# State-space stage of a hybrid decoder step: four instead of eight quads of value pages weighed ahead of the output tiles

**Profile.** The page is one execution under the profiler, slowest core; times in us unless marked ns, Lnnn a source line. Parts: engine busy times, 40 slices in busy tenths (PEclk is TensorE's granted clock), DMA queues, the critical chain, the costliest instruction groups (busy, mean ns, idle before and its releaser), DMA issues. The chain is left out here.

```text
span 2765.6 us, 46151 instructions
## 1 busy us (share of the span) xinstructions
PE 2583.4 (93%) x15791; PEld 2096.5 (76%) x15791; DVE 2024.7 (73%) x2889; ACT 856.1 (31%) x1564; POOL 486.1 (18%) x644
## 2 busy tenths in 40 slices
PE   6798999999999999997869889998979999999998
PEld 4367766676766667885645789885979999999998
DVE  7659989899989976787874472645477777777777
ACT  4431212211121214008952640423242222222225
POOL 1021244544444451220113000010000000000000
PEclk7899999999999999999999999999989999999999
DMA  9966699989889985543449631136111111111211
GB/s 354 353 221 207 218 320 323 326 312 324 307 301 320 325 282 167 147 128 74 123 184 328 207 126 31 47 122 221 39 31 57 51 46 46 46 46 46 60 46 77
DMA packets 347974, 483.07 MB, mean 175 GB/s; under 512 B 31848, under 2 KB 229349, under 8 KB 345870
## 3 DMA queue, kind: packets, MB, share of 16 engines
q1 hardware_dynamic: 304886, 338.15, 36.7%
q0 software_dynamic: 42496, 142.33, 14.8%
q10 hardware_dynamic: 408, 0.31, 0.0%
HBM read 455.97 MB, written 24.72 MB: 174 GB/s over the span
## 5 line engine op out<-in xcount | busy, mean ns | idle before, releaser
L636 DVE TENSOR_TENSOR ffn_kt<-ffn_kt,ffn_q 128x1024 f32<-128x1024 f32 x224 | 317.4, 1417 | 37.1 <-DMA ffn_kt<-in_cache_k_dram 36.9
L121 PE MATMUL banks<-ffn_ghi,whi 128*128 128x344 f32 (+1 forms) x880 | 317.9, 361 | 21.1 <-DVE xT L2324 10.6
L89 ACT ACTIVATE whi<-raw 128x1024 fp32r<-128x1024 f32 (+1 forms) x113 | 116.9, 1040 | 656.7 <-PE banks L123 592.4
L123 PE MATMUL banks<-ffn_ghi,wlo 128*128 128x344 f32 (+1 forms) x880 | 309.4, 352 | 0.0
L122 PE MATMUL banks<-ffn_glo,whi 128*128 128x344 f32 (+1 forms) x880 | 308.4, 350 | 0.0
L121 PE MATMUL banks<-a_hhi,whi 128*128 128x512 f32 x704 | 287.4, 408 | 4.4 <-DVE xT L1854 3.0
L122 PE MATMUL banks<-a_hlo,whi 128*128 128x512 f32 x704 | 278.6, 396 | 0.0
L123 PE MATMUL banks<-a_hhi,wlo 128*128 128x512 f32 x704 | 278.6, 396 | 0.0
L641 DVE TENSOR_REDUCE ffn_z<-ffn_kt 128x16 f32<-128x1024 f32 x224 | 272.6, 1217 | 5.7
L623 POOL DMA_DIRECT2D ffn_vt<-in_cache_v_dram x384 | 207.3, 541 | 255.4 <-issue 253.4
L121 PEld LDWEIGHTS banks<-ffn_ghi,whi 128*128 128x128 f32 x880 | 166.0, 189 | 72.4 <-issue 25.3
(11 more groups left out here) (515 smaller groups left out, 5917.5 us busy)
## 6 DMA issues: line engine op xcount, KB each, us to landing
ffn_kt<-in_cache_k_dram SPq DMA_DIRECT2D x448, 256.0 KB, 4.5
ffn_vt<-in_cache_v_dram POOLq DMA_DIRECT2D x384, 256.0 KB, 5.2
raw<-in_w_ffn_gate_dram SPq DMA_DIRECT2D x44, 512.0 KB, 4.9
raw<-in_w_ffn_up_dram SPq DMA_DIRECT2D x44, 512.0 KB, 5.1
raw<-in_w_ffn_down_dram SPq DMA_DIRECT2D x44, 512.0 KB, 4.5
last_kt<-in_cache_k_dram POOLq DMA_DIRECT2D x64, 256.0 KB, 3.1
s_vt<-in_cache_v_dram SPq DMA_DIRECT2D x64, 256.0 KB, 6.0
s_vt<-in_cache_v_dram POOLq DMA_DIRECT2D x64, 256.0 KB, 5.8
```

Of the source, the lines that this page charges most:

```text
L89: act.activation(self.k.whi[(c + self.first) % W_RING][:, 0:self.width], self.slots[s][:, 0:self.width], ACT.Copy).then_inc(self.hi_done, 1)
L121: pe.matmul(out, whi, rhi, start=first, stop=False)
L123: return pe.matmul(out, wlo, rhi, start=False, stop=last)
L636: v.tensor_tensor(keys, keys, q, ALU.mult).then_inc(self.k_times_q, 1)
```

**Timings so far.**

| | before |
|---|---|
| median of 3 runs | 2768.19 us (2767.69 to 2768.8) |
| profiled execution, its own time | 2767.19 us |
| span of the profile | 2765.6 us |
| TensorE (PE) busy | 2583.4 us (93%) |
| VectorE (DVE) busy | 2024.7 us (73%) |
| ScalarE (ACT) busy | 856.1 us (31%) |
| mean rate of the DMA | 175 GB/s |

**Reference program.**

```python
# samples: past values under stick-breaking weights; pages of 128 tokens, found by page_table
w = sb_weights(z, q_pos, k_pos)
o = einsum('bhqk,bkhd->bqhd', w[..., :past], v_past) + einsum(..., w[..., past:], v_new)

# state-space model: s_t = A s_(t-1) + B u_t (complex, diagonal), then
y = einsum('blgp,gcp->blgc', s_re, c_re) - einsum('blgp,gcp->blgc', s_im, c_im)
g = gelu(y + d_skip * u)
out = g * sigmoid(g @ w_glu + b_glu)
```

**Change tried.** The call ahead of the outputs weighs 4 quads instead of 8. The calls behind it stay as they are, and each takes the next quad that is left:

| place in TensorE's order | quads before | quads after |
|---|---|---|
| ahead of the outputs | 8 | 4 |
| behind each of y tiles 0 to 3 (two each) | 8 | 8 |
| ahead of the transposed final states | 1 | 1 |
| behind each of y tiles 4 to 7 (one each) | 4 | 4 |
| behind each of the 8 ysample tiles (one each) | 8 | 8 |
| ahead of turns 0 to 7 (one each while any is left) | 3 | 7 |

```diff
                 def weigh(count):
                     for _ in range(count):
                         n = next(quads_of_values, None)
                         if n is not None:
                             late_v.weigh(pe, n)
-                weigh(8)
+                weigh(4)
                 pe.wait_ge(q["v"], self.ssm_early)
                 pe.wait_ge(q["toep_in"], 16)
                 pe.wait_ge(q["ck_in"], 32)
```

**Predicted.** TensorE and the page loads were taken to bound the stage by turns. Copies hidden between quads save 3.2 us before glu, passed on whole: 2768.2 - 3.2 = 2765.0 us, with 2761.0 to 2769.0 holding it 8 times in 10.

**Effect.** New time over old: 1.0016, so close to no change.

The changed kernel takes 2773.51 us against 2768.62 us for the kernel before (medians of 20 runs each); the ratio is 1.0016, with a 95% interval of 1.0010 to 1.0022. By the ratio it is slower by about 4.4 us (the medians differ by 4.9 us), where 3.2 us less were forecast.

The account below looks back on a forecast made before the run.

Parts of the forecast that it names:

- the forecast gain of 3.2 us: On the way to glu: with copies hidden between quads, whi starts at about 1536.3, not 1539.46; stages behind shift by 3.2 us.
- the outputs start when toep lands: Ahead of the outputs: they start at about 1447.8 instead of waiting for a page, so TensorE resumes some 2 us sooner.
- the last quad at about 1536 us: At the stage's end: page loads at about 380 GB/s and the later ring release put it there, against 1535.1 before.
- the price of the first tile: At the first output tile: its length, during which page loads could starve, was taken as about 4 us.
- the copies of the turns hide between the quads: Behind the last quad: copies of turns 2 to 5, 3.89 us before, hide between quads now reaching up to turn 6.
- every saving pass on unchanged: Behind the turns: the stages from glu on shift by as much as is saved before them, 3.2 us.
- The strongest way to the other side: Page loads starved behind the first tile never catch up; last quad near 1543, whi 3.5 us later, kernel 2771.7 us.

**Why the prediction was wrong.**

The forecast was 2765.0 us, 3.2 us less than before; measured were 4.4 us more. In the words used here, a quad is four pages of past values and the products that weigh them, a tile is one of the outputs of the state-space model, and a turn is the transpose of one of its results. The main cause is TensorE's granted clock behind an idle gap. Ahead of the outputs TensorE waits 12.8 us for a load (toep), and its clock is at 0.50 (1.2 GHz) when it resumes. The kernel before resumed with quads of value pages, and the clock was back some 3.7 us later, ahead of the first output tile. The changed kernel resumes with the output tile, and the clock stays at 0.50 for 11.0 us, over the tile (7.46 us in place of 4.2) and two quads (3.57 us in place of 1.92). With the gap filled by throwaway products, so that the clock stayed at 1.00, the changed kernel was 0.08% faster than the one before (ratio 0.9992, 0.9983 to 1.0001) in place of 0.16% slower, and its stage 7.67 us shorter than without the fill. The kernel before gained 0.09% from such a fill (0.9991, 0.9982 to 1.0001), so at full clock the two are alike in time, and the loss is gone; the forecast gain of 3.2 us is neither shown nor excluded by the times there, though in the profiles the filled stage was 2.57 us shorter with four quads ahead than with eight. With no work added, only two quads weighed ahead of the first tile instead of behind it, no loss was measurable either (ratio 1.0003, 0.9995 to 1.0012), and the stage was 3.85 us shorter than the changed kernel's. The fill moves the eighth tile's end by 6.60 us in the changed kernel and by nothing in the one before (85.99 us behind the stage's start against 85.94), which is why the cost belongs to the change.

The Trainium skill, "TensorE: Matmul & The Clock Gate", in "What's actually happening", says that TensorE's clock is at half by default and that activity releases it; the trace agrees in part, with 0.50 behind 12.78 us without work and 1.00 later, but with the tile first the clock stayed at 0.50 for 11.0 us of work without a break. The Trainium skill, on the same page in "Loop structure matters more than you think", warns of a wait for a DMA ahead of products that then run cold, which is what this kernel's first tile does.

Step by step:

- That the outputs start when toep lands, some 2 us before TensorE used to resume, was right: 31.11 us behind the stage's start against 33.06.
- The step that failed was the last quad at about 1536 us, 0.9 us later than before. What it had wrong is the price of the first tile, which the forecast names as about 4 us: that is a tile at full clock, with nothing set down for the clock behind the gap. It took 7.46 us. The ring of page slots was released that much later, the loads stood still for some 5 us, and the last quad ended at 1543.67, or 7.0 us later in the stage than before. At full clock, with the gap filled, it ended 0.3 us sooner than before.
- That the copies of the turns hide between the quads was right: 4.1 us less from the last quad to the first low part of gT (8.85 to 4.74 us), forecast 3.9. They did not pay for the four quads, though: from the eighth tile to that low part the stage is 6.05 us longer, and 5.5 to 6.5 us longer than before in every version with whole pages that has four more quads there. These quads come at the pace of their pages: from the eighth tile to the last quad such versions took 42.0 to 43.0 us at a DMA share of 0.96 to 0.98, the kernel before 32.6 us at 0.87. That has to be earned ahead of the eighth tile's end, where 3.18 us came, and 9.78 come with the gap filled.
- The glu products behind lost another 1.16 us. They too resume behind a gap at 0.50, and stayed there for 5.8 us (until about 1556.0), before for 3.2 us. The forecast had let every saving pass on unchanged.
- The strongest way to the other side was put at 2771.7 us, with the last quad near 1543 and the loads starved behind the first tile. Its times came nearly true, and so did its course, but for the price of the tile: it took the tile at about 4 us, and at that price, with the gap filled, the loads did not stop and the last quad was not late. The loads stood still for some 5 us because the tile was slow.

What stays open: with half of each page loaded, the stage with four quads ahead was still 4.13 us longer than with eight, while the times of the two did not differ (ratio 0.9966 for both); this does not part clock and pages, since a late quad still took 2.2 to 2.3 us, paced by GpSimd's issue of its pages. With eight quads ahead and one fewer behind each early tile, so that four are left for the turns without the slow restart, the profiled stage was 2.24 us longer than before, while the times showed no loss (ratio 0.9997, 0.9989 to 1.0006). So a small net cost of the late quads alone is neither shown nor excluded. The profiled span after is 8.7 us longer than before, and only 4.03 us of that lie in the stage; the rest, in single executions, was not traced to the change.

**What to carry to other kernels.**

A duration taken from the middle of a stage holds only at the clock of that middle: before work is moved to the place behind an idle gap, read the granted clock there, and price the work at it. Quads that waited for their loads anyway lost nothing at the low clock here (the eighth tile ended at the same time with the gap filled), so such work is what to try behind a gap; work on which the next loads or stages hang should come when the clock is back. And a quad moved is not a quad hidden: count at both ends what the old place gives back and what the new place takes.

**What was not expected of the hardware.**

How long the clock stayed at 0.50 behind the gap went with what ran first, though TensorE was busy throughout: 3.5, 3.7 and 5.0 us (5.7 us with half loads) with quads, each four products of 128x32 weights with 512 columns, 11.0 us with a tile (products of 128x128 and 64x128) and then two quads, and some 9.7 us with the same tile and half loads. In both cases with a tile first, the clock came back only in the quads behind it or at their end. Each figure is from one profiled execution, and why the two kinds of work differ was not tried.

The clock also fell without a gap. In the changed kernel it was at 0.50 from about 1518.4 to 1528.6 us, among the small products of the samples' outputs, with TensorE busy throughout; in the kernel before for 6.8 us at the same place, and in the kernels with the gap filled not at all there. It is no rival for the main cause: with the fill, the way from the eighth tile to the first low part of gT was only 0.6 us shorter in the changed kernel and 1.4 us in the one before.

GpSimd never issued two pages less than 1.14 us apart in any of these kernels, and near the end of the stage this pace took over when the pages were halved: a late quad still took 2.2 to 2.3 us, against 2.5 to 3.0 us with whole pages.
